# Eight tiles of the z and gate products as seven block products each, with the 31-tap steps moved out of their rounds

### Which function is being tuned?

```python
# split_in cuts the features of u into u_glu, z, xbc, dt, gate_a, gate_b

def first_block(x, ...):
    h = layer_norm(x, ln_in_g, ln_in_b)
    u = h @ w_in                                  # (256, 1024) @ (1024, 11296)
    u_glu, z, xbc, dt_raw, gate_a, gate_b = split_in(u)
    y_a = conformer_branch(u_glu, ...)            # 31-tap depthwise convolution, norm, product
    y_b = ssd_branch(z, xbc, dt_raw, ...)         # 4-tap convolution, state-space scan, silu(z) gate
    mix = (sigmoid(gate_a) * y_a + sigmoid(gate_b) * y_b) @ w_o
    h = layer_norm(ALPHA * h + mix, ln1_g, ln1_b)
    h = layer_norm(ALPHA * h + conv_ffn(h, ...), ln2_g, ln2_b)
    return h

def reference(x, ...):
    return second_block(first_block(x, ...), ...) # modulated attention and 32 experts, top 2
```

### What was edited?

In rounds 3 to 6 (z units 1 to 3 and gate unit 0) each tile is cut into 2 x 2 blocks: two halves of the inner dimension, two groups of output features, two halves of the tokens. Seven products of sums of blocks replace eight products of blocks. The token sums are made once (in `resid`, whose own content is now made by ScalarE after the last gate tile). The weight sums are made per tile on VectorE, four additions, a round ahead, in two parts around the additions that put the results together. ScalarE copies two finished blocks of each tile out of its bank. Rounds 3 to 5 hold no 31-tap steps; ten come before the decays in round 0, twelve in round 1, and 34 after the scale of `yz`. Three buffers hold the units of these rounds in place of two, and the ninth load of the `w_ada` rows stands after those of ssm_out.

```diff
-TAPS = (((1, 0, 6),), ((1, 6, 12),), ((1, 12, 23),), ((1, 23, CK),), ((2, 0, 11),), ((2, 11, 22),),
-        ((2, 22, CK), (3, 0, 2)), ((3, 2, 13),))
+TAPS = (((1, 0, 10),), ((1, 10, 22),), ((1, 22, 30),), (), (), (), ((1, 30, CK), (2, 0, 7)), ((2, 7, 20),))
+LATE_TAPS = (((2, 20, 28),), ((2, 28, CK), (3, 0, CK)))
...
+FIRST_BLOCKS, NFAST_IN = 3, 8
+def in_blocks(r):
+    return FIRST_BLOCKS <= r < FIRST_BLOCKS + NFAST_IN // 2
...
+        if in_blocks(r):
+            out += [(name, 2 * u), ("ssd", r), (name, 2 * u + 1)]
+        else:
+            out += some(name, 2 * u, 2 * u + 2) + [("ssd", r)]
...
+IN_THREE = dict(zip(range(UNIT["z"][0], UNIT["z"][0] + 6), (4, 0, 1, 4, 0, 1)))
...
+        in_sets = [[v3(arena[:, o + 512 * q:o + 512 * (q + 1)], P) for q in range(3)] for o in (24576, 26112)]
+        in_fixes = [v3(arena[:, o:o + 512], P) for o in (27648, 28160, 23792)]
+        in_tokens = [v3(resid_t[:, 512 * q:512 * (q + 1)], P) for q in range(4)]
...
-            summed_with = {2: (0, 1), 3: (2,), 4: (3,), 5: (4,), 6: (5,), 7: (6, 7), 8: (8,)}
+            summed_with = {2: (0, 1), 3: (2,), 4: (3,), 5: (4,), 6: (5,), 7: (6, 7)}
...
+            wait_read(sp, TILE[in_tile(NFAST_IN - 1)])
+            load_ada(8)
...
+            def in_block(i, block):
+                name, t = in_tile(i)
+                b = v3(bank[TILE[name, t] % NB][:], P)
+                w = v3(weights_at(unit_number(name, t // 2)), 512)
+                s1, s2, s4 = in_sets[i % 2]
+                t1, t2, t3, t4 = in_tokens
+                def raw(k, h, m):
+                    o = (2 * (t % 2) + m) * P
+                    return w[:, 4 * h + k, o:o + P]
+                if block == "first":
+                    open_tile(name, t)
+                    pe.wait_ge(sem_("sums_ready"), i + 2)
+                else:
+                    pe.wait_ge(sem_("fast_fixed"), fast_count("in", "first" if block == "second" else "second", i))
+                for p in BLOCK[block]:
+                    for k in range(4):
+                        left, right = {
+                            "p1": (raw(k, 0, 0), hT[:, k, TOK[0]]), "p2": (raw(k, 1, 0), hT[:, 4 + k, TOK[0]]),
+                            "p3": (s4[:, k, :], hT[:, 4 + k, TOK[1]]), "p4": (raw(k, 1, 1), t4[:, k, :]),
+                            "p5": (s1[:, k, :], t1[:, k, :]), "p6": (s2[:, k, :], t2[:, k, :]),
+                            "p7": (raw(k, 0, 1), t3[:, k, :])}[p]
+                        last = mm(b[:, SLOTS[p], :], left, right, start=k == 0, stop=k == 3)
+                last.then_inc(tile_done if block == "third" else sem_("fast_part"), 1)
...
-                unit_512(name, u, hT)
+                i = 2 * (rnd - FIRST_BLOCKS)
+                if in_blocks(rnd):
+                    for block in ("first", "second"):
+                        in_block(i, block)
+                        in_block(i + 1, block)
+                    in_block(i, "third")
+                else:
+                    unit_512(name, u, hT)
...
+                if in_blocks(rnd):
+                    in_block(i + 1, "third")
...
-            wait_all_read(act, "h")
-            f(resid_t[:], hT_t[:], ACT.Copy, scale=ALPHA).then_inc(sem_("resid_ready"), 1)
...
+            def read_whole(name, t, i=None):
                 b = wait_tile(act, name, t)
+                if i is not None:
+                    act.wait_ge(sem_("fast_fixed"), fast_count("in", "third", i))
                 dst, func, scale = (z_t, ACT.Silu, 1.0) if name == "z" else (ga_t, ACT.Tanh, 0.5)
                 f(dst[:, t * 512:(t + 1) * 512], b[:], func, scale=scale).then_inc(read_sem(name, t), 1)
+            def copy_in(i):
+                act.wait_ge(sem_("fast_part"), part_count("in", "first", i))
+                if i >= 3:
+                    act.wait_ge(sem_("fast_fixed"), fast_count("in", "third", i - 3))
+                name, t = in_tile(i)
+                f(in_fixes[i % 3][:, 0:4:2, :], v3(bank[TILE[name, t] % NB][:], P)[:, 0:4:3, :], ACT.Copy
+                  ).then_inc(sem_("fast_copied"), 1)
...
+                    if c and in_blocks(rnd):
+                        copy_in(2 * (rnd - FIRST_BLOCKS))
                     act.wait_ge(sem_("seg_masked"), n + 1)
                     f(ein[:, c, :], ein[:, c, :], ACT.Exp, scale=-1.0).then_inc(sem_("exp_done"), 1)
+                i = 2 * (rnd - FIRST_BLOCKS)
+                if in_blocks(rnd):
+                    copy_in(i + 1)
...
+            act.wait_ge(tile_done, TILE["gate", 7] + 1)
+            f(resid_t[:], hT_t[:], ACT.Copy, scale=ALPHA).then_inc(sem_("resid_ready"), 1)
...
+            do(tt(t1, b12, b11, ALU.subtract))
+            do(tt(t2, b22, t1, ALU.subtract))
+            own.add(tt(t4, b21, t2, ALU.subtract))
+            own.wait()
+            tt(t3, b22, b12, ALU.subtract).then_inc(sem_("sums_ready"), 1)
...
+            def sum_in(i, some=range(4)):
+                name, t = in_tile(i)
+                n, j = unit_number(name, t // 2), t % 2
+                w = weights_at(n).rearrange("p (k j m c) -> p k j m c", k=KD, j=2, m=2)
+                a11, a12, a21, a22 = (w[:, 4 * h:4 * h + 4, j, m, :] for m in range(2) for h in range(2))
+                s1, s2, s4 = in_sets[i % 2]
+                for q in some:
+                    if q == 0:
+                        dve.wait_ge(dense_in[buffer(n)], arrived(n))
+                        if i >= 2:
+                            dve.wait_ge(sem_("fast_part"), part_count("in", "first", i - 2))
+                        do(tt(s1, a21, a22, ALU.add))
+                    elif q == 1:
+                        do(tt(s2, s1, a11, ALU.subtract))
+                    elif q == 2:
+                        do(tt(s4, a12, s2, ALU.subtract))
+                    else:
+                        tt(a21, a11, a21, ALU.subtract).then_inc(sem_("sums_ready"), 1)
+            def in_places(i):
+                name, t = in_tile(i)
+                return v3(bank[TILE[name, t] % NB][:], P), in_fixes[i % 3]
+            def in_first(i):
+                b, f = in_places(i)
+                dve.wait_ge(sem_("fast_copied"), copy_count("in", i))
+                tt(f[:, 3, :], f[:, 0, :], b[:, 2, :], ALU.add).then_inc(sem_("fast_fixed"), 1)
+                dve.wait_ge(sem_("fast_fixed"), fast_count("in", "first", i))
+                own.add(tt(f[:, 1, :], f[:, 3, :], f[:, 2, :], ALU.add))
+            def in_second(i):
+                b, f = in_places(i)
+                dve.wait_ge(sem_("fast_part"), part_count("in", "second", i))
+                own.wait()
+                tt(f[:, 3, :], f[:, 3, :], b[:, 2, :], ALU.add).then_inc(sem_("fast_fixed"), 1)
+            def in_third(i):
+                b, f = in_places(i)
+                wait_tile(dve, *in_tile(i))
+                dve.wait_ge(sem_("fast_fixed"), fast_count("in", "second", i))
+                do(tt(b[:, 0:2, :], f[:, 0:2, :], b[:, 0:2, :], ALU.add))
+                tt(b[:, 2:4, :], f[:, 3:4, :].to_broadcast([P, 2, P]), b[:, 2:4, :], ALU.add
+                   ).then_inc(sem_("fast_fixed"), 1)
+            def some_taps(slices):
+                for p, a, b in slices:
+                    if a == 0:
+                        first_tap(p)
+                    taps(p, max(a, 1), b)
+            dve.wait_ge(sem_("ada_summed"), 32)
             for rnd, (name, u) in enumerate(ROUNDS):
                 if rnd == 3:
                     scale_tokens(TURNED[1])
                 if rnd % 2 == 0:
                     mask_products(rnd // 2)
-                decay_step(rnd, 0)
-                decay_step(rnd, 1)
+                i = 2 * (rnd - FIRST_BLOCKS)
                 if name == "xbc":
+                    some_taps(TAPS[rnd])
+                    decay_step(rnd, 0)
+                    decay_step(rnd, 1)
                     xbc_conv(2 * u)
                     xbc_conv(2 * u + 1)
-                for p, a, b in TAPS[rnd]:
-                    if a == 0:
-                        first_tap(p)
-                    taps(p, max(a, 1), b)
-                skip(rnd)
-            taps(3, 13, 20)
+                    skip(rnd)
+                elif in_blocks(rnd):
+                    more = i + 2 < NFAST_IN
+                    decay_step(rnd, 0)
+                    if more:
+                        sum_in(i + 2, (0, 1))
+                    in_first(i)
+                    if more:
+                        sum_in(i + 2, (2, 3))
+                    in_first(i + 1)
+                    decay_step(rnd, 1)
+                    in_second(i)
+                    if more:
+                        sum_in(i + 3, (0, 1))
+                    in_second(i + 1)
+                    if more:
+                        sum_in(i + 3, (2, 3))
+                    some_taps(TAPS[rnd])
+                    in_third(i)
+                    skip(rnd)
+                    in_third(i + 1)
+                else:
+                    decay_step(rnd, 0)
+                    decay_step(rnd, 1)
```

(69 more changed lines are left out.)

### Where does the old version spend its time?

The page is one execution under the profiler, slowest core; times in us unless marked ns, Lnnn a source line. Parts: engine busy times, 40 slices in busy tenths (PEclk is TensorE's granted clock), DMA queues, the critical chain, the costliest instruction groups (busy, mean ns, idle before and its releaser), DMA issues.

```text
span 1308.8 us, 20373 instructions
## 1 busy us (share of the span) xinstructions
PE 1280.7 (98%) x7963; PEld 924.3 (71%) x7978; DVE 769.1 (59%) x1590; ACT 341.5 (26%) x748; POOL 55.6 (4%) x60
## 2 busy tenths in 40 slices
PE   8999999999999999999999999999999999999997
PEld 6888888888889999999895898743334334443332
DVE  4798586893575998786787876234323333333232
ACT  3232544330203222300553431223112111121112
POOL 0001113000000011100000000000000000000001
PEclk9999999999999999999999999999999999999999
DMA  8979333334786545356535157689999999999995
GB/s 282 374 279 337 129 113 130 129 129 156 265 310 208 180 152 171 95 130 236 193 129 189 69 202 292 262 307 375 428 429 427 427 429 426 428 427 427 424 422 215
DMA packets 123741, 351.11 MB, mean 268 GB/s; under 512 B 4865, under 2 KB 66561, under 8 KB 110337
## 3 DMA queue, kind: packets, MB, share of 16 engines
q1 hardware_dynamic: 122032, 348.68, 69.9%
q10 hardware_dynamic: 1616, 1.14, 0.3%
HBM read 348.76 MB, written 1.05 MB: 267 GB/s over the span
## 4 chain that ended last, share of the span: by engine, by line
PE 84%; DVE 7%; DMA 5%; issue 1%; ACT 1%; DVEq 1%; POOLq 0%; POOL 0%; ACTq 0%
PE bank L981 28%; PE bank L1604 22%; PE bank L1286 9%; PE bank L1034 6%; DMA arena<-in_w_gate 5%; PE bank L1302 3%; PE bank L1572 3%; PE bank L1694 3%; PE bank L1406 2%; DVE arena L2340 1%; PE bank L1381 1%; DMA dense<-in_w_in 1%; PE bank L1224 1%; PE bank L1328 1%; PE bank L1366 1%
## 5 line engine op out<-in xcount | busy, mean ns | idle before, releaser
L981 PE MATMUL bank<-hT,dense 128*128 128x256 f32 x1152 | 252.2, 380 | 0.8 <-ACT hT L1795 0.8
L981 PEld LDWEIGHTS bank<-hT,dense 128*128 128x128 f32 x1152 | 217.7, 190 | 34.1 <-issue 4.9
L1604 PE MATMUL bank<-arena,scratch 128*64 128x512 f32 x768 | 189.0, 599 | 3.9 <-DMA arena<-in_w_gate 3.9
L981 PE MATMUL bank<-arena,dense 128*128 128x256 f32 x704 | 153.9, 380 | 0.2 <-DVE arena L2461 0.2
L981 PEld LDWEIGHTS bank<-arena,dense 128*128 128x128 f32 x704 | 133.3, 190 | 19.6 <-issue 1.8
L1604 PEld LDWEIGHTS bank<-arena,scratch 128*64 128x64 f32 x768 | 59.4, 138 | 102.4 <-issue 94.6
L1604 PE MATMUL bank<-arena,hT 128*64 128x512 f32 x416 | 113.4, 595 | 0.7 <-ACT hT L2154 0.7
L2340 DVE SCALAR_TENSOR_TENSOR arena<-arena,par 128x256 f32<-128x256 f32 x240 | 99.4, 487 | 2.1 <-DVE arena L2313 1.9
L3093 DVE TENSOR_TENSOR scratch<-scratch,bank 128x512 f32<-128x512 f32 x64 | 41.2, 684 | 91.9 <-PE bank L1694 90.4
L3111 DVE SCALAR_TENSOR_TENSOR resid<-bank,lamp,resid 128x512 f32<-128x512 f32 x32 | 24.0, 751 | 94.3 <-PE bank L1604 94.3
L1604 PEld LDWEIGHTS bank<-arena,hT 128*64 128x64 f32 x416 | 34.7, 137 | 62.3 <-issue 60.0
(11 more groups left out here) (451 smaller groups left out, 1877.1 us busy)
## 6 DMA issues: line engine op xcount, KB each, us to landing
arena<-in_w_down SPq DMA_DIRECT2D x22, 2048.0 KB, 25.1
arena<-in_w_gate SPq DMA_DIRECT2D x21, 2048.0 KB, 22.8
dense<-in_w_in SPq DMA_DIRECT2D x18, 2048.0 KB, 8.5
arena<-in_w_up SPq DMA_DIRECT2D x15, 2048.0 KB, 22.9
arena<-in_w_ada SPq DMA_DIRECT2D x12, 2048.0 KB, 12.4
dense<-in_w_up SPq DMA_DIRECT2D x10, 2048.0 KB, 21.4
arena<-in_w_up SPq DMA_DIRECT2D x14, 1024.0 KB, 22.1
dense<-in_w_ffn_up SPq DMA_DIRECT2D x12, 1024.0 KB, 7.7
```

The lines of the kernel that those rows point to most:

```text
L981: last = mm(dst, chunk(k, m), src[:, k, :], start=k == 0, stop=k == k_n - 1)
L1604: last = mm(dst[e * CAP:(e + 1) * CAP, :], tokens(k, e), w[e][k], start=k == 0, stop=k == k_n - 1)
```

### How fast was the old version?

| | us |
|---|---|
| time, median of 3 runs | 1310.17 (1309.75 to 1311.48) |
| profiled execution, its time | 1310.57 |
| its span | 1308.8 |
| PE busy | 1280.7 (98%) |
| DVE busy | 769.1 (59%) |
| ACT busy | 341.5 (26%) |
| POOL busy | 55.6 (4%) |
| the window 190 to 220 (end of round 3, round 4): PE, DVE, ACT, POOL busy | 30.00, 19.54, 12.68, 5.27 |
| one VectorE addition of 128x128 beside a bank; of 128x256 into a bank | 0.29; 0.43 |
| idle of PE before a DVE result from 100 to 380, in three waits | 2.3 |

### What did the forecast say?

TensorE, never idle from 190 to 380 us, was taken to bound the rounds: -6.1 + 2.7 for stalls + 0.2 for small waits = -3.2 us, giving 1307.0 us, between 1303.8 and 1311.5.

### What happened to the run time?

The edit cost 0.63% of the run time.

The changed kernel takes 1319.19 us (median of 4, 1317.61 to 1319.65) against 1310.82 us of the kernel before in the same comparison: a ratio of 1.0063, 95% interval 1.0045 to 1.0080. It is slower by 8.4 us, where 1307.0 was forecast. In the comparisons of the experiments the kernel before took 1310.51 us (e1 to e4) and 1310.55 us (e5, e6), and the ratios there refer to these.

The account below looks back on a forecast made before the run.

Parts of the forecast that it names:

- The rounds go at TensorE's pace and a unit drops from 14.0 to 12.5 us, 1.5 us per round: Rounds 3 to 6: TensorE, never idle, sets the pace; seven products save 1.5 us per round, 6.1 us at most.
- VectorE is too slow in rounds 4 to 6, worst in round 5 through ScalarE's late reads, 2 to 3 us: Rounds 4 to 6 and the start of 7: ScalarE reads the second tile late, losing 2 to 3 us, most in round 5.
- such stretching: VectorE beside neighbouring work: a multiplication of 0.7 us took 1.76; no separate term in the sum.
- The strongest way to slower: VectorE behind in all four rounds, TensorE stalled 2 to 3 us at both blocks, lag to the norm: 1313 us.
- The ends look covered: Around the block rounds: taps move behind the scale of yz, early token sums are absorbed; no loss expected.
- The token sums are absorbed early: Early on VectorE: the token sums add 2.8 us, which its waits for loads should absorb.
- The steps behind the scale of yz fit under ssm_out: After the scale of yz: 34 steps, about 27.5 us, run under ssm_out, where VectorE was idle.
- The 8.9 us that it read for 22 steps: VectorE in the rounds: 22 convolution steps took 8.9 us, so the steps that leave make room.
- Later stages shift whole: Stages after the rounds: they move by the full change in time; no term of their own.

Follow-up runs that it names:

- e1: The changed kernel with round 2's eight 31-tap steps moved behind the scale of yz, all work kept: 1313.89 us, 1.0026 of the kernel before.
- e4: The changed kernel with the 29 steps of rounds 6 and 7 and behind round 7 narrowed to 8 columns, round 2 left as it is: 1315.66 us.
- e5: e1 with, in addition, 24 31-tap steps left out in round 6, round 7 and behind round 7: 1307.01 us, 0.9971 of the kernel before.
- e6: e1 with, in addition, round 6's eight steps put behind the tiles' last additions and the skip, all work kept: 1311.40 us, 1.0005 of before.

### Why was the prediction wrong?

The forecast was 1307.0 us, from a gain of 6.1 in four rounds, less 2.7 for stalls in rounds 4 to 7 and 0.2 for small waits. Measured were 1319.19 us, 8.4 more than the kernel before.

**The main cause** is VectorE's queue in round 2, one round before the block products begin. (VectorE fills each round with steps of the 31-tap convolution, and `skip` ends it.) The eight weight sums of the first two tiles stand there ahead of eight 31-tap steps, and `skip`, last in the round, begins 4.05 us later; 0.95 us of that comes from round 1, whose twelve steps now stand ahead of its decays. TensorE needs the bank that `skip` reads for its turned tokens, waits 5.2 us in place of 1.1, and then runs at 0.50 and 0.68 of its clock for 4 us (about 1.6 us lost). With round 2's eight steps moved behind the scale of yz the kernel took 1313.89 us, 5.3 less; the kernel before, with six unused additions in that round and plain products throughout, took 1317.73, 7.2 more than without them.

Point by point:

- *The rounds go at TensorE's pace and a unit drops from 14.0 to 12.5 us, 1.5 us per round.* The kind of gain is right, the size of this term off. (TensorE was never idle from 190 to 380 us but for one wait of 0.15.) Undisturbed rounds gained 1.1 us (rounds 4 and 6), and 1.2 in round 3 of the kernel with round 2's steps moved; at 1.1 us per round that makes some 4.5 us in place of 6.1, by this estimate. The last block of the second tile stands apart there, after the state-space products, with a small gap on either side. Round 3 itself got 0.3, at the lower clock.
- *VectorE is too slow in rounds 4 to 6, worst in round 5 through ScalarE's late reads, 2 to 3 us.* The place and nearly the size were right: round 5 had waits of 1.56 and 0.43 us, a net loss of 1.2 us, and rounds 4 and 6 had no stall. The reason was only in part the one given. ScalarE's exponential, which VectorE waited for ahead of its sums, came 0.8 us later after the opening of the round than in round 4. But the larger part, 2.0 us, is two sums that took 1.76 and 1.64 us while GpSimd multiplied; the prediction named such stretching and gave it no term. ScalarE's copy itself was done 2.6 us before VectorE came to it.
- *The ends look covered.* This step failed, twice. The first end, round 2, was not costed at all: the sum took the added VectorE work only in the rounds that hold block products, although the sums for the first pair of tiles are made ahead of them, in a round where TensorE already waited 1.1 us for the same `skip`. VectorE work added there goes straight into the time: the six unused additions made `skip` 4.7 us later and TensorE's wait 4.7 us longer, and the low clock came on top.
- The second end is the norm of the heads. The prediction looked at the scale of yz behind it, and saw late taps move out of its way. But the steps after round 7, eight in place of seven, stayed ahead of the additions of squares, round 7 got 13 steps in place of 11, and the eight of round 6 stood ahead of the additions that let ScalarE read its tiles, so that the exponentials and decays of round 7 were late. TensorE waited 2.7 us for the squares, where it had waited for nothing, and from round 7 to the last gate unit 3.3 us were lost. With the steps of this stretch narrowed to 8 columns VectorE took 2.5 us less for them and TensorE's wait fell to 0.5 us. With the steps of round 2 moved and those of round 6 put behind these additions the kernel took 1311.40 us; with the steps of round 2 moved and 24 steps of this stretch left out instead, 1307.01, which is 3.5 us under the kernel before. Up to the last gate unit that kernel gained 3.4 us, 1.2 of it at the end of round 2, where the kernel before waits 1.1 us, and 2.2 from the block products.
- *The token sums are absorbed early*: right, round 0 opens at the same time within 0.1 us. *The steps behind the scale of yz fit under ssm_out*: right, the norm's sum had no wait, even with 42 steps there. The 8.9 us that it read for 22 steps are 22 instructions, two to a step, so 11 steps; the 27.5 us for 34 steps counts them rightly.
- *Later stages shift whole*: nearly. A wait of 0.6 us for conv_out's weights came in, with about 0.9 us in all. Why is not shown; the change also put the ninth load of the `w_ada` rows behind those of ssm_out, and no run took that back. Some 1.2 us more appear at the end, where the kernel waits several times for expert weights. The last of these waits is 2.12 us in the changed kernel, at 1250 us, and the granted clock is 0.71 and 0.50 in the next two windows of 2 us; in the kernel before the last one is 0.41 us and the clock stays at 1.00. The kernel with the steps of round 2 moved has such a last wait too (2.17 us), the one with those of round 6 moved as well does not (0.41 us). So 1 to 2 us between two of these kernels can come from there; each of these readings is of one profiled execution.

The sum as measured, in us: +4.5 to the start of round 3; -0.3, -1.1, +1.2, -1.1 for rounds 3 to 6; +3.3 at the norm of the heads; -0.3 to the start of ssm_out, where an old wait of 0.15 is gone; +0.9 at conv_out; +1.2 later. The profiled executions differ by 8.2 in all (1317.0 and 1308.8); the terms are rounded.

The strongest way to slower that the prediction named, VectorE behind in all four rounds and 1313 us, was not what happened: the block rounds together came out 1.3 us ahead. Only its last part, a lag that reaches the norm, came true in kind, and there it was the number and the order of the 31-tap steps.

### What carries over to other kernels?

When work for a stage is prepared one stage ahead, cost the stage that prepares it, down to the last instruction of its queue and the bank or buffer which that one frees: a wait that is already there before the change takes every added microsecond. Work that only fills gaps has to stand behind whatever another engine waits for, and it must leave the round into which new work comes. A longer wait of the matrix engine can cost more than itself: here waits of 4.4 to 5.8 us were each followed by some microseconds at about half the clock.

### What did the runs show of the hardware?

- TensorE's granted clock fell after idle waits of 4.4 to 5.8 us, to between 0.50 and 0.68 over the next 4 to 6 us. It stayed at 1.00 after a wait of 2.0 us ahead of the last gate unit, but of four waits of 2.07 to 2.12 us for weights near the end of the kernels before and after, three were followed by a window of 2 us at 0.50 or 0.51. The same wait of 5.2 us was followed by 0.50 and 0.68 in one execution and by 0.50, 0.50 and 0.62 in another, which lost 1.0 us more. Behind the wait of 5.8 us a unit that takes 14.08 us took 15.87.
- A loop step of two VectorE instructions, each waiting on a semaphore for the last but one, began every 0.80 us at 256 columns and every 0.78 us at 8. Narrowing whole runs of 8 to 13 steps saved 0.7 to 0.8 us a run, leaving steps out saved 0.8 us a step.
- Sums of 128x512 on VectorE took 1.76 and 1.64 us beside GpSimd's multiplications, 0.69 where GpSimd did not work.
